# Sliding-window attention: another key order for the second head, values turned by full transposes, fillers in two units only

### Which function is being tuned?

```python
def swa_sink_attention(h, w_q, w_o, sinks, k_band, v_band, bias, mask):
    q = (h @ w_q).reshape(B, NB, BLOCK, SWA_KV_HEADS, SWA_GROUP, SWA_HEAD_DIM)
    s = jnp.einsum('bnqhgd,bnkhd->bnhgqk', q, k_band).astype(jnp.float32) * (SWA_HEAD_DIM ** -0.5)
    s = s + bias[None, None]
    s = jnp.where(mask[None, :, None, None], s, -jnp.inf)
    ...
    m = jnp.maximum(jnp.max(s, axis=-1, keepdims=True), sink)
    e = jnp.exp(s - m)
    p = e / (jnp.sum(e, axis=-1, keepdims=True) + jnp.exp(sink - m))
    o = jnp.einsum('bnhgqk,bnkhd->bnqhgd', p.astype(v_band.dtype), v_band)
    return o.reshape(B, S, SWA_HEADS * SWA_HEAD_DIM) @ w_o
```

### What does the change do?

The second head's probabilities are laid down with their last 64 keys first (columns 192 to 255) and the first 128 keys behind them, so GpSimd scales them with two instructions instead of one. The middle transposed block then holds the last 64 keys of both heads, and the first and third hold 128 keys of a head each. The values are turned for both heads of a pair at once by 128-column transposes, twelve and two for the halo, where there were 64-wide ones per head; ScalarE alone copies them out, in four copies, and VectorE's two copies go. Units other than the sixth and the seventh have no filler product now (one before); these two keep three, and the first keeps its three others.

```diff
--- before.py
+++ after.py
@@ -283,7 +283,8 @@
         KTt = view("k_window", s_at, 6144, 2 * W).rearrange("p (t c) -> p t c", t=2)
         VTt = view("v_window", s_at, 6664, 2 * W).rearrange("p (t c) -> p t c", t=2)
         qT = view("q_own", s_at, 7184, KT * OWN).rearrange("p (k c) -> p k c", k=KT)
-        vtok = view("v_tokens", s_at, 8224, 2 * 512).rearrange("p (n j b t c) -> p n j b t c", n=2, j=2, b=2, t=2)
+        v_long = view("v_tokens", s_at, 8224, 512).rearrange("p (b t n c) -> p b t n c", b=2, t=2, n=2)
+        v_short = view("v_tokens_last", s_at, 8736, 256).rearrange("p (b t c) -> p b t c", b=2, t=2)
         pT = view("probs_turned", s_at, 9248, 2 * 3 * P).rearrange("p (q c) -> p q c", q=2)
         probs = view("probs", s_at, 10016, 2 * 2 * KB).rearrange("p (q c) -> p q c", q=2)
 
@@ -303,7 +304,6 @@
         q_halo = view("q_halo", spare_at, 0, 2 * 32).rearrange("p (t c) -> p t c", t=2)
         v_halo = view("v_halo", spare_at, 64, 256)
         st_halo = view("soft_halo", spare_at, 320, HK + 1)
-        v_first = view("v_tokens_halo", spare_at, 456, P).rearrange("p (t c) -> p t c", t=2)
 
         raw_places = [raw[:, r, :] for r in range(3)] + [
             view("raw3", ktab_at, 1024, 1024), view("raw4", turned_at, 0, 1024),
@@ -353,7 +353,7 @@
 
         def pool_count(s):
 
-            return s + 1 - (1 if s >= HALO_AT else 0)
+            return 2 * (s + 1 - (1 if s >= HALO_AT else 0))
 
         def weighted_bank(s):
 
@@ -935,16 +935,12 @@
                     pe.wait_ge(kv_out, 4)
                     for b in range(2):
                         for t in range(2):
-                            at, to = K_AT[b], HD * (2 * b + t)
-                            low, high = slice(0, HD), slice(HD, P)
-                            pe.transpose(bank(4)[:, to:to + HD], VTt[low, t, at:at + P], ident[low, low])
-                            pe.transpose(bank(5)[:, to:to + HD], VTt[high, t, at + HD:at + KB], ident[high, high])
-                            pe.transpose(bank(4)[low, 256 + to:256 + to + HD], VTt[low, t, at + P:at + KB], ident[low, low])
-                            pe.matmul(bank(5)[high, 256 + to:256 + to + HD], VTt[high, t, at:at + HD], ident[high, high],
-                                      start=True, stop=True)
+                            at, to = K_AT[b], P * (2 * b + t)
+                            pe.transpose(bank(4)[:, to:to + P], VTt[:, t, at:at + P], ident)
+                            pe.transpose(bank(5)[0:HD, to:to + P], VTt[:, t, at + P:at + KB], ident)
+                            pe.transpose(bank(7)[:, to:to + P], VTt[:, t, at + HD:at + KB], ident)
                     for t in range(2):
-                        pe.transpose(bank(6)[0:HALO, P * t:P * t + P], VTt[:, t, HK_AT:K_AT[0]], ident)
-                        last = pe.transpose(bank(7)[:, HD * t:HD * t + HD], VTt[high, t, K_AT[0]:K_AT[0] + P], ident[high, high])
+                        last = pe.transpose(bank(6)[0:HALO, P * t:P * t + P], VTt[:, t, HK_AT:K_AT[0]], ident)
                     last.then_inc(v_turned, 1)
 
             def hold_clock(n, b):
@@ -962,7 +958,7 @@
                 if s == 0:
                     keep_clock(3, 0)
                 else:
-                    hold_clock(3 if s in (HALO_AT, HALO_AT + 1) else 1, s % 2)
+                    hold_clock(3 if s in (HALO_AT, HALO_AT + 1) else 0, s % 2)
                 pe.wait_ge(sc_prob, s + 1)
                 own, to = probs[:, s % 2], bank(s % 2)
                 if s == HALO_AT:
@@ -990,7 +986,7 @@
                             at = 2 * QH * j
                             heads = pT[0:rows, s % 2, at:at + 2 * QH].rearrange("p (i t r a n) -> p t n a r i", i=2, t=2, r=2, a=2)
                             for n in range(2):
-                                own = v_first[:, t] if n else vtok[:, 0, 0, 0, t]
+                                own = v_long[:, 0, t, n]
                                 if j == 1:
                                     own = v_halo[0:rows, P * t + HD * n:P * t + HD * n + HD]
                                 last = pe.matmul(bank(2 + s % 2)[HD * n:HD * n + HD, 8 * t:8 * t + 8], own, heads[:, t, n],
@@ -1000,10 +996,10 @@
                 t, _, b = unit(s)
                 to = bank(2 + s % 2)
                 keys_of = pT[:, s % 2]
-                pe.matmul(to[0:HD, 0:P], vtok[:, 0, 0, b, t], keys_of[:, 0:P], start=True, stop=False)
-                pe.matmul(to[HD:P, 0:P], vtok[:, 1, 0, b, t], keys_of[:, 2 * P:3 * P], start=True, stop=False)
-                pe.matmul(to[0:HD, 0:P], vtok[0:HD, 0, 1, b, t], keys_of[0:HD, P:2 * P], start=False, stop=True)
-                pe.matmul(to[HD:P, 0:P], vtok[HD:P, 1, 1, b, t], keys_of[HD:P, P:2 * P], start=False,
+                pe.matmul(to[0:HD, 0:P], v_long[:, b, t, 0], keys_of[:, 0:P], start=True, stop=False)
+                pe.matmul(to[HD:P, 0:P], v_long[:, b, t, 1], keys_of[:, 2 * P:3 * P], start=True, stop=False)
+                pe.matmul(to[0:HD, 0:P], v_short[0:HD, b, t], keys_of[0:HD, P:2 * P], start=False, stop=True)
+                pe.matmul(to[HD:P, 0:P], v_short[HD:P, b, t], keys_of[HD:P, P:2 * P], start=False,
                           stop=True).then_inc(pv_done, 1)
 
             def out_product(d, k):
@@ -1385,10 +1381,11 @@
                 act.activation(qT[:, i, :], bank(i % 4)[:, 0:OWN], ACT.Copy, scale=HD ** -0.5).then_inc(q1_out, 1)
                 if i == 1:
                     act.wait_ge(v_turned, 1)
+                    act.activation(v_long.rearrange("p b t n c -> p (b t n c)"), bank(4), ACT.Copy).then_inc(v_tok, 1)
                     for n in range(2):
-                        act.activation(vtok[:, n, 0].rearrange("p b t c -> p (b t c)"), bank(4 + n)[:, 0:256],
-                                       ACT.Copy).then_inc(v_tok, 1)
-                    act.activation(v_first.rearrange("p t c -> p (t c)"), bank(7)[:, 0:P], ACT.Copy).then_inc(v_tok, 1)
+                        rows = slice(HD * n, HD * n + HD)
+                        last_keys = bank(5 + 2 * n)[rows].rearrange("p (b t n c) -> p b t n c", b=2, t=2, n=2)[:, :, :, n]
+                        act.activation(v_short[rows], last_keys, ACT.Copy).then_inc(v_tok, 1)
                     act.activation(v_halo[0:HALO], bank(6)[0:HALO, 0:256], ACT.Copy).then_inc(v_tok, 1)
                 if i >= 6:
                     exponentials(i - 6)
@@ -1902,9 +1899,6 @@
                 feed(N_KV + i + 2)
 
             v.wait_ge(v_tok, 4)
-            for n in range(2):
-                rows = slice(HD * n, HD * n + HD)
-                link(v.tensor_copy(vtok[rows, n, 1].rearrange("p b t c -> p (b t c)"), bank(4 + n)[rows, 256:512]))
             v.memset(ps.rearrange("p (b c) -> p b c", b=8)[:, 4:8, KB:KB + 1], 0.0).then_inc(v_tok, 1)
             v.wait_ge(v_tok, 5)
 
@@ -2046,11 +2040,13 @@
                 gp.wait_ge(sc_den, s + 1)
                 if s > 1:
                     gp.wait_ge(pt_done, s - 1)
-                gp.tensor_tensor(probs[:, s % 2, KB:2 * KB], st[:, s % 4, KB + 1:2 * KB + 1],
-                                 stat[:, s % 4, 0, 1:2].to_broadcast([P, KB]), ALU.mult).then_inc(sc_prob_pool, 1)
+                e = st[:, s % 4, KB + 1:]
+                for to, at, wide in ((KB, P, KB - P), (2 * P, 0, P)):
+                    gp.tensor_tensor(probs[:, s % 2, to:to + wide], e[:, at:at + wide],
+                                     stat[:, s % 4, 0, 1:2].to_broadcast([P, wide]), ALU.mult).then_inc(sc_prob_pool, 1)
 
             probs_scaled(0)
-            gp.wait_ge(sc_prob_pool, 1)
+            gp.wait_ge(sc_prob_pool, 2)
             gp.wait_ge(q1_out, KT)
             for t in range(2):
                 for n in range(2):
```

### Where does the old version spend its time?

The page is one execution under the profiler, slowest core; times in us unless marked ns, Lnnn a source line. Parts: engine busy times, 40 slices in busy tenths (PEclk is TensorE's granted clock), DMA queues, the critical chain, the costliest instruction groups (busy, mean ns, idle before and its releaser), DMA issues.

```text
span 885.3 us, 15513 instructions; the slowest of 8 cores (877.2 to 885.3 us)
## 1 busy us (share of the span) xinstructions
PE 831.3 (94%) x6207; PEld 768.6 (87%) x6207; DVE 630.0 (71%) x1035; ACT 378.4 (43%) x685; POOL 120.7 (14%) x135
## 2 busy tenths in 40 slices
PE   4389999999999999899998999999999999999996
PEld 2277998888899999899996999999997878899974
DVE  2886775877957775798876999999885453543476
ACT  2254561312332223234454666665544454333374
POOL 0000000000000000000003555553001210122210
PEclk9599999999999999999998999999998999999999
DMA  8998773445257665986791788887973253578894
GB/s 227 339 313 254 219 221 117 141 140 170 73 174 222 225 237 182 291 273 220 212 300 47 230 268 278 270 278 227 329 242 116 73 167 103 177 264 296 293 306 180
DMA packets 58166, 192.46 MB, mean 217 GB/s; under 512 B 6172, under 2 KB 12653, under 8 KB 57838
## 3 DMA queue, kind: packets, MB, share of 16 engines
q1 hardware_dynamic: 49712, 177.67, 62.2%
q10 hardware_dynamic: 8382, 13.80, 5.4%
HBM read 187.72 MB, written 3.72 MB: 216 GB/s over the span
## 4 chain that ended last, share of the span: by engine, by line
PE 64%; DVE 16%; DMA 7%; issue 6%; ACT 4%; POOL 1%; SPq 1%; DVEq 0%; POOLq 0%; ACTq 0%
PE ps L509 15%; PE ps L510 15%; PE ps L511 14%; PE ps L854 8%; DMA raw<-in_stream 5%; DVE w_split L1455 3%; DVE raw L1438 2%; ACT w_split L1100 2%; PE ps L927 2%; PE ps L1011 2%; DMA raw_first<-in_stream 2%; DVE raw_first L1438 1%; PE ps L573 1%; POOL small L1985 1%; PE ps L771 1%
## 5 line engine op out<-in xcount | busy, mean ns | idle before, releaser
L1455 DVE TENSOR_TENSOR w_split<-raw,w_split 128x1024 fp32r<-128x1024 f32 x164 | 208.3, 1275 | 58.1 <-ACT w_split L1100 56.9
L1100 ACT ACTIVATE w_split<-raw 128x1024 fp32r<-128x1024 f32 x164 | 172.4, 1056 | 144.5 <-DMA raw<-in_stream 100.5
L509 PE MATMUL ps<-tokens,w_split 128*128 128x260 f32 (+1 forms) x448 | 145.4, 325 | 13.2 <-DVE tokens L1513 11.3
L511 PE MATMUL ps<-tokens,w_split 128*128 128x260 f32 (+1 forms) x448 | 142.7, 318 | 0.0
L510 PE MATMUL ps<-tokens,w_split 128*128 128x260 f32 (+1 forms) x448 | 142.1, 317 | 0.0
L1438 DVE SCALAR_TENSOR_TENSOR raw<-raw,c_row 128x1024 f32<-128x1024 f32 x96 | 116.9, 1224 | 15.4 <-DMA raw<-in_stream 15.2
L509 PE MATMUL ps<-h_layer,w_split 128*128 128x260 f32 x384 | 110.6, 288 | 3.7 <-POOL h_layer L2021 3.7
L510 PE MATMUL ps<-h_layer,w_split 128*128 128x260 f32 x384 | 108.5, 283 | 0.0
L511 PE MATMUL ps<-h_layer,w_split 128*128 128x260 f32 x384 | 108.4, 282 | 0.0
L509 PEld LDWEIGHTS ps<-tokens,w_split 128*128 128x128 f32 x448 | 85.9, 192 | 22.7 <-issue 11.1
L1985 POOL TENSOR_TENSOR small<-small 65x4 f32<-65x4 f32 (+3 forms) x13 | 12.9, 994 | 577.0 <-DVE small L1477 326.3
(11 more groups left out here) (262 smaller groups left out, 1690.0 us busy)
## 6 DMA issues: line engine op xcount, KB each, us to landing
raw<-in_stream SPq DMA_DIRECT2D x312, 512.0 KB, 5.3
raw_first<-in_stream SPq DMA_DIRECT2D x16, 512.0 KB, 17.0
raw<-in_xt SPq DMA_DIRECT2D x8, 512.0 KB, 5.1
x_keys<-in_x ACTq DMA_DIRECT2D x2, 1528.0 KB, 14.9
gs_dram<-spare ACTq DMA_DIRECT2D x16, 130.0 KB, 4.6
silu_g<-gs_dram ACTq DMA_DIRECT2D x1, 2080.0 KB, 9.0
x_keys<-in_x SPq DMA_DIRECT2D x1, 1040.0 KB, 13.6
qtab<-in_qtab ACTq DMA_DIRECT2D x1, 1040.0 KB, 9.3
```

The source lines that it names most:

```text
L509: pe.matmul(o, wh, xh, start=first, stop=False)
L511: return pe.matmul(o, wl, xh, start=False, stop=last)
L1100: act.activation(split(m)[:, 0, :], landed(act, PLACE[m]), ACT.Copy).then_inc(w_hi, 1)
L1455: v.tensor_tensor(split(m)[:, 1, :], landed(v, PLACE[m]), split(m)[:, 0, :].bitcast(F32), ALU.subtract).then_inc(raw_used, 1)
```

### What were the times without the change?

| | us |
|---|---|
| time, median of three runs | 885.85 |
| profiled execution, device time | 887.05 |
| its span, slowest core (core 0) | 885.3 |
| spans of the other cores | 877.2 to 884.3 |
| TensorE matmul busy | 831.3 (94%) |
| VectorE busy | 630.0 (71%) |
| ScalarE busy | 378.4 (43%) |
| GpSimd busy | 120.7 (14%) |

### Faster or slower?

Run time stayed within half a per cent, down by 0.36%.

| | before | after |
|---|---|---|
| time, median of 20 runs each, us | 886.56 | 883.62 |
| profiled execution, us | 887.05 | 882.77 |
| its span, slowest core, us | 885.3 (core 0) | 881.0 (core 4) |
| spans of the other cores, us | 877.2 to 884.3 | 873.8 to 878.8 |

The ratio after to before is 0.9964, 95% interval 0.9952 to 0.9976: 3.2 us faster, between 2.1 and 4.3. The medians leave nothing out; the ratio leaves out executions in which a die ran at a lowered clock, which both kernels have.

The account below looks back on a forecast made before the run. TensorE was taken as the bound from the queries through nine attention units. Turning 1.1, clock 1.0 and fillers 1.9 sum to 4.0 us of 885.85; with the clock term perhaps partly lost, forecast 882.2 us, range 879.8 to 885.6.

Parts of the forecast that it names:

- The turning of the values: Value transposes before the query product: 14 mostly full ones take 1.8 us instead of 2.86, 1.1 us saved.
- The margin added for the two-row ones: In the value transposes: about 1.5 us for all 14, raised to 1.8 us to allow for the two-row ones.
- The clock: Query product behind the value transposes: full transposes probably keep the granted clock; 1.55 us lost before, 1.0 us counted as gain.
- The fillers: Attention units: six 512-column products of up to 0.43 us go, 2.6 us at most; 1.9 us counted.
- VectorE and GpSimd as the next bound: Attention units: VectorE needs about 1.9 us per unit but runs two ahead; GpSimd holds it a little, off the path.
- GpSimd's split: Scaling of probabilities: a second, small instruction adds perhaps 0.2 us to GpSimd's 0.5 and holds VectorE a little.
- Cores with no dip: Whole kernel: cores without a clock dip end only 2 us sooner, so the clock term may be partly lost.
- The strongest way to the other side: Attention units without fillers: clock falls in two or more stretches, 1.55 us each, giving about 887 us; no separate chance given.

### Why was the prediction right in outcome, and what in it was off?

The forecast was 882.2 us, 4.0 us off the time before (885.85 us, three runs; 886.56 over twenty), with a range of 879.8 to 885.6; measured were 883.62 us and a ratio of 0.9964 (0.9952 to 0.9976), 3.2 us. The main cause of the gain is that TensorE's own stream of instructions got shorter where nothing else bounds the kernel. The attention units take 16.9 us instead of 18.5 on every core, because six filler products are gone, and the way from the first value transpose to the first scores takes 7.0 us instead of 8.4 on a core with no clock dip, because 14 transposes over all 128 rows replace 20 pieces, 18 of them 64 columns wide. These two make 3.0 us on every core. On some cores the granted clock fell to 0.50 behind the narrow transposes, which cost 1.65 us there (10.08 - 8.43). The kernel before had this on 7 of 16 cores in two executions, and on none of eight in a third with the same transposes and only fillers out: 0.5 to 0.7 us per core on average. With full transposes no core of 24, in three kernels, had it. The stretches thus add up to 3.5 to 3.7 us per core, and the measured 3.2 (2.1 to 4.3) can't tell how much of the clock's part reaches the slowest core.

**The turning of the values: 1.1 us forecast, 1.33 measured (2.86 to 1.53), and 0.11 more in the query product behind it (5.57 to 5.46).** The price per full transpose, 0.11 us read from the transposes of the probabilities, was right for all fourteen. The margin added for the two-row ones was not needed: they take 0.11 us each as well, where in the old mix of shapes each took 0.20.

**The clock: 1.0 us forecast, 0.5 to 0.7 by the cores that had the dip.** The forecast was that the clock falls behind the narrow pieces and keeps up behind the full transposes. The runs fit that; the size was too large. The forecast read one core that had the dip (query product 7.22 us, now 5.37) and a weight of about two thirds; in fact fewer than half of the cores had it. Narrow transposes once: 7 of 24 cores dip, and on all seven the clock falls within 0.6 us behind the last of them. Issued twice: 6 of 8, on five of them while they still run. With fillers between them: none of 8. Full transposes: none of 24. In all of these TensorE stands as busy without a gap in the records from the first transpose to the first scores, so the busy share doesn't show the risk. The Trainium skill, TensorE: Matmul & The Clock Gate, section "What's actually happening", says that the gate follows how busy TensorE has recently been and that its observation is free-running, not started by the kernel. By that rule the same kernel would dip on some cores and not on others, and so it does here: 4 of 8, 3 of 8. Busy as the profile counts it doesn't decide it, though: it was 100% there on the cores that dipped and on those that didn't.

Two things about this cause are not shown. The full transposes are both fuller and shorter (1.53 us instead of 2.86), and no run tells which of the two keeps the clock. And the chips differ: the run with fillers between the narrow transposes and two of the three executions with full ones were on a chip on which the plain narrow transposes didn't dip in their one profiled execution either, while doubled and single ones (6 of 8, 3 of 8) were compared on another. So the none of 8 with fillers between can be chance or the chip. What bears the argument is where and when the clock falls, and that it falls earlier and for longer with the narrow work doubled.

**The fillers: 1.9 us forecast, 1.6 measured; this step failed in its reading.** The forecast took the 0.43 us entry in front of each unit's transposes as the filler's price and expected units of 1.38 us. They take 1.54. About 0.15 to 0.2 us of that entry is the step from the 64x64 pieces of the scores to a full-array weight load. It stays when the filler goes and then stands in front of the transposes: 0.48 us instead of 0.33. The filler's price was 0.43 + 0.33 - 0.48 = 0.28 us in five units, and 0.23 in the sixth, whose filler stood behind full-array work; together 1.6. Rows of the kernel before could have told. In its chain three fillers in a row take 0.90 us, so the further ones take (0.90 - 0.43) / 2 = 0.235 each, and the filler behind the output product is entered with 0.23:

```profile
...
733.17 0.90 PE ps L954 x3
...
738.75 0.23 PE ps L954
...
```

In its timeline of weight loads the idle time behind the scores stands before the filler, and none before the transposes:

```profile
...
726.15 0.19 PEld L954 LDWEIGHTS ps<-gated_ffn 128*128 128x128 f32 x1 [0.28 <-issue]
726.28 0.46 PEld L976 LDWEIGHTS ps<-tab,probs 128*128 128x128 f32 x3
...
```

After the change it stands before the transposes:

```profile
...
722.93 0.25 PEld L904 LDWEIGHTS ps<-k_window,q_own 64*64 64x64 f32 x4
723.46 0.31 PEld L972 LDWEIGHTS ps<-tab,probs 128*128 128x128 f32 x3 [0.28 <-ACT probs_turned L1369]
...
725.92 0.34 PEld L904 LDWEIGHTS ps<-k_window,q_own 64*64 64x64 f32 x6
...
726.53 0.31 PEld L972 LDWEIGHTS ps<-tab,probs 128*128 128x128 f32 x3 [0.28 <-issue]
...
```

The idle time is 0.28 us whether ScalarE's copy or "issue" is named, so it is not a wait for ScalarE. The Trainium skill, TensorEngine Tiling (Array Packing), section "Key Properties", says that changing the tiling mode drains TensorE. The trace fits that in kind: the first 128x128 work behind smaller pieces is entered 0.15 us longer. The idle time of the weight loads there is not one number: 0.28 us behind the 64x64 loads of the scores, 0.17 us behind those of the value products and before a 64-wide load behind 128-wide ones. That drain is the cause is inferred from the shapes, not isolated by a run.

**VectorE and GpSimd as the next bound: feared, and absent.** The forecast held 0.7 us of the fillers' 2.6 back in case VectorE, at about 1.9 us per unit, would set the pace and the two units with three fillers were needed to let it catch up. With the fillers taken out of these two units as well, attention fell from 16.9 to 15.4 us, with two idle times of 0.22 and 0.23 us put down to ScalarE's copies, where 0.17 stands in any case, and none put down to VectorE. The loss was in the price of a filler, not in a wait. So the 1.9 us came near 1.6 partly by luck: the 0.7 held back for a wait that didn't come made up for a filler priced too high (6 x 0.43 instead of 1.6 in all). That GpSimd's split would hold VectorE up was wrong in sign: the scale fell from 0.66 to 0.45 us.

**Cores with no dip.** The forecast also said that they end only 2 us sooner. Its own terms give 1.1 + 1.9 = 3.0 us there, and 3.0 was measured.

**The strongest way to the other side, a clock fall in attention without fillers, did not happen.** The granted clock was 1.00 on all eight cores through the units with the fillers out in the old order, out in the new order, and out of all units but the first. That the units' work is denser than the old turning (scores run on four quarters of the array, and each unit has three full transposes) may be why; no run tests it.

**The key order** that gives the change its name has no measurable effect on the pace. With it and the fillers put back the units take 18.5 to 18.6 us, as before. What it serves is the turning: the last 64 keys of both heads lie in one block, so the values come from full transposes.

**What stays open.** How often the kernel before dips is known from 24 cores only, and the share of the clock in the 3.2 us is no better than that. The times of single changes overlap: ratio 0.9968 (0.9948 to 0.9988) with only turning and key order changed, 0.9986 (0.9963 to 1.0008) with only the fillers out. The split of the gain rests on the stretches, which, but for the dip, agree to 0.1 us over the cores. Whether full transposes of the old length would keep the clock, and whether the chip matters for the dip, is open too.

### What carries over to other kernels?

Don't price a filler, or any instruction between two shapes of matmul, by its own entry, which can hold a change of shape that stays when it goes: here the entry was 0.43 us, the second and third of a row cost 0.235 each, and taking one out gave 0.28. Before keeping fillers for the clock, take them out and read the granted clock of that stretch on every core: here they bought nothing in attention, while the dip stood behind a stretch in which TensorE was 100% busy with narrow pieces. Where a difference is a third of a percent, compare stretches over all cores between fixed instructions; the total of the slowest core scatters by more.

### What did the runs show of the hardware?

- The granted clock can fall to 0.50 behind, or within, a stretch without any idle time of TensorE in the records: on 7 of 24 cores behind 2.86 us of mostly 64-wide transposes, on 6 of 8 behind or within 4.9 us of them, costing 1.65 us and up to 3.1 us.
- VectorE's 128x192 scale takes 0.32 us where it starts 0.1 us or more ahead of GpSimd's. Where the two start within 0.05 us of each other, it takes 0.66 us beside one GpSimd instruction of 0.50 us, and 0.45 us beside two smaller ones (0.29 us for the first, by the minimum). The excess is 0.34 and 0.13 us; the difference, 0.21 us, is that of 0.50 and 0.29. The Trainium skill, SBUF — State Buffer, section "Who interferes with whom", says that VectorE in a two-port mode and GpSimd contend for a shared pair of ports, which the first holds for its whole instruction. The sizes fit that if GpSimd had the ports first, although VectorE's records start 0.04 us ahead of GpSimd's (721.54 and 721.58 us after the change); no run here isolated it.
- Transposes of 32-bit data over all 128 rows, with 128, 64 or 2 columns of weights, all pass in 0.11 us, back to back.
